# Lent places for the first tile's tokens and two weight chunks of an output projection

**Profile.** The page is one execution under the profiler, slowest core; times in us unless marked ns, Lnnn a source line. Parts: engine busy times, 40 slices in busy tenths (PEclk is TensorE's granted clock), DMA queues, the critical chain, the costliest instruction groups (busy, mean ns, idle before and its releaser), DMA issues. The chain is left out here.

```text
span 1088.3 us, 14384 instructions
## 1 busy us (share of the span) xinstructions
PE 1033.0 (95%) x5381; PEld 861.6 (79%) x5381; DVE 651.6 (60%) x1209; ACT 535.2 (49%) x915; POOL 177.4 (16%) x135
## 2 busy tenths in 40 slices
PE   8999999999999999999999999959999999999966
PEld 6998998897887689998656878748888888888722
DVE  4526755245654740003754136779999999999537
ACT  6634433314221532114544012268999999999522
POOL 0003221100000022200002100013223466422100
PEclk9999999999999999999999999959999999999988
DMA  9601111225000652104562001269999999999185
GB/s 315 204 1 66 49 39 39 97 92 213 1 1 0 230 176 98 39 20 178 218 262 79 1 39 58 78 235 420 420 419 418 393 398 417 403 401 377 53 327 189
DMA packets 55036, 203.06 MB, mean 187 GB/s; under 512 B 10550, under 2 KB 19247, under 8 KB 41399
## 3 DMA queue, kind: packets, MB, share of 16 engines
q1 hardware_dynamic: 44183, 181.61, 44.1%
q0 software_dynamic: 10784, 20.52, 5.2%
HBM read 189.52 MB, written 28.36 MB: 200 GB/s over the span
## 5 line engine op out<-in xcount | busy, mean ns | idle before, releaser
L510 PE MATMUL bank<-regA_r,regW_r 128*128 128x352 f32 (+1 forms) x456 | 149.4, 328 | 0.0
L509 PE MATMUL bank<-regA_r,regW_r 128*128 128x352 f32 (+1 forms) x456 | 149.3, 327 | 0.0
L1483 ACT ACTIVATE regY_r<-expert_w 128x1024 fp32r<-128x1024 f32 x105 | 109.5, 1063 | 4.7 <-DMA expert_w<-in_we 3.0
L347 POOL TENSOR_TENSOR regW_r<-regW,regW_r 128x1024 fp32r<-128x1024 f32 x19 | 47.6, 2508 | 355.1 <-ACT regW_r L334 355.1
L508 PE MATMUL bank<-expert_w_r,regS_r 128*128 128x512 f32 x256 | 103.6, 405 | 1.4 <-DVE regS_r L2236 1.4
L1483 ACT ACTIVATE regW_r<-expert_w 128x1024 fp32r<-128x1024 f32 x87 | 90.8, 1062 | 5.3 <-PE bank L510 2.9
L2218 DVE TENSOR_TENSOR expert_w_r<-expert_w,regY_r 128x1024 fp32r<-128x1024 f32 x74 | 88.8, 1214 | 0.0
L508 PE MATMUL bank<-regY_r,regW_r 128*128 128x352 f32 (+1 forms) x264 | 88.0, 333 | 0.5 <-ACT regB L1171 0.5
L509 PEld LDWEIGHTS bank<-regA_r,regW_r 128*128 128x128 f32 x456 | 86.4, 190 | 0.4
L510 PEld LDWEIGHTS bank<-regA_r,regW_r 128*128 128x128 f32 x456 | 86.0, 189 | 0.0
L1180 ACT ACTIVATE regS<-regX 128x1024 f32<-128x1024 f32 (+1 forms) x17 | 18.0, 1059 | 123.4 <-DVE regX L1820 123.4
(11 more groups left out here) (349 smaller groups left out, 2437.3 us busy)
## 6 DMA issues: line engine op xcount, KB each, us to landing
expert_w<-in_we SPq DMA_DIRECT2D x96, 1024.0 KB, 10.2
regY<-in_cache_mem_v SPq DMA_DIRECT2D x6, 1024.0 KB, 7.1
regW<-in_wbc SPq DMA_DIRECT2D x11, 512.0 KB, 3.5
regS<-in_x_prompt SPq DMA_DIRECT2D x8, 512.0 KB, 6.9
regX<-in_x_prompt SPq DMA_DIRECT2D x8, 512.0 KB, 6.5
regW<-in_wq SPq DMA_DIRECT2D x8, 512.0 KB, 3.6
regA<-in_kct SPq DMA_DIRECT2D x4, 1024.0 KB, 7.9
normed_tokens<-regS SPq DMA_DIRECT2D x8, 512.0 KB, 2.6
```

The lines of the kernel that those rows point to most:

```text
L347: eng.tensor_tensor(lo, raw, hi.bitcast(F32), ALU.subtract).then_inc(w_lo[name], 1)
L509: nc.tensor.matmul(out, stays[1], moves[0], start=False, stop=False)
L510: ins = nc.tensor.matmul(out, stays[0], moves[0], start=False, stop=last)
L1483: nc.scalar.activation(part_hi[u % HI], part_raw[n % RAW], ACT.Copy).then_inc(m_wh, 1)
```

**Old kernel.**

- time, median of 3 runs: 1086.43 us (1086.29 to 1087.43)
- profiled execution, its own time: 1090.14 us
- its span: 1088.3 us
- TensorE matmul busy: 1033.0 us, 95% of the span
- VectorE busy: 651.6 us, 60%
- ScalarE busy: 535.2 us, 49%
- mean granted TensorE clock: 0.975 of full speed

**Task.**

```python
p = rmsnorm(x, g_mix) @ w_in
a_u = jax.nn.gelu(p[..., OFF_AU:OFF_AV])
a_v = layernorm(jax.nn.gelu(p[..., OFF_AV:OFF_BB]), ln_a_g, ln_a_b)
y_a = chunk_gate(a_u, a_v, w_s, b_s)
z_b = p[..., OFF_BC:OFF_BX] * p[..., OFF_BX:OFF_CZ]
conv, new_conv = short_conv(z_b, conv_buf, w_conv)
y_b = p[..., OFF_BB:OFF_BC] * conv
y_c, new_pool = pool_mix(p[..., OFF_CZ:D_IN], pool_buf, start, w_pool, s_pool)
x = x + jnp.concatenate([y_a, y_b, y_c], axis=-1) @ w_out
x = x + cross_attn(rmsnorm(x, g_x), mem_k, mem_v, w_xq, w_xo)
x = x + hier_moe(rmsnorm(x, g_ffn), w_rg, b_rg, w_re, b_re, w_e1, w_e3, w_e2)
```

**Modification.** The first tile's hi tokens go into columns 5,120 to 6,143 of `regX` (`A0_hi`), the hi parts of the first two `O` chunks into columns 3,072 to 5,119. ScalarE rounds these two chunks before the copies of the third convolution's `C`, and rounds the first tile's tokens without waiting for the last projection's end. VectorE corrects the two chunks ahead of the third convolution and the first tile's tokens between its second and third output. Afterwards ScalarE copies the two hi chunks to their old places (`O_own`) for tiles 1 to 8. Residual tiles 0 to 2 are loaded earlier; tiles 3 to 8 wait also for the second tile's hi tokens and the first tile's sum.

```diff
-        regX = sb("regX", NT * D)
+        regX, regXr = region("regX", NT * D)
...
+        A0_hi = v3(regXr, 5 * D, KD, P)
+        O_own = [regYr[:, D * k:D * k + D] for k in range(2)]
...
-            chunk(("O", k), "v", raw, (regYr, D * k), D)
+            chunk(("O", k), "v", raw, (regXr, D * (3 + k)) if k < 2 else (regYr, D * k), D)
...
                         hi, lo = chunk_ready(("O", k))
+                        if t > 0 and k < 2:
+                            hi = O_own[k]
+                        tokens = A_hi[:, k, cols_of(t)] if t > 0 else A0_hi[:, k, :]
                         for h in range(2):
-                            product(ps[h][0:r, :], (A_hi[:, k, cols_of(t)], B_lo[:, k, cols_of(t)]),
+                            product(ps[h][0:r, :], (tokens, B_lo[:, k, cols_of(t)]),
...
             filled(sp, ("C", 2, 2))
             for k in range(4, 6):
                 o_load(k)
+            for t in range(3):
+                load(X[:, t], x_rows(t), s_xr[0])
...
             filled(sp, ("TP",))
             sp.wait_ge(s_outs, 16 * 6)
-            for t in range(NT):
+            sp.wait_ge(x_hi[0], 2)
+            emptied(sp, ("O1", 0, 1))
+            for t in range(3, NT):
                 load(X[0:rows_of(t), t], x_rows(t), s_xr[t // 3])
...
             columns_hi(10)
+            act.wait_ge(s_wo[0], 64)
+            for k in range(2):
+                hi_of(act, ("O", k))
             c_copies(2)
...
                 if t == 0:
-                    for c in range(3):
-                        filled(act, ("B", 2, c))
-                tokens_hi(0, t, B_f)
+                    nc.scalar.activation(A0_hi, B_f[:, :, cols_of(0)], ACT.Copy).then_inc(x_hi[0], 1)
+                else:
+                    tokens_hi(0, t, B_f)
 
             mixed_hi(0)
-            for k in range(KD):
+            for c in range(3):
+                filled(act, ("B", 2, c))
+            for k in range(2, KD):
                 act.wait_ge(s_wo[0 if k < 4 else 1 if k < 6 else 2], (64, 32, 32)[0 if k < 4 else 1 if k < 6 else 2])
                 hi_of(act, ("O", k))
+            for k in range(2):
+                nc.scalar.activation(O_own[k], chunk_at["O", k][2], ACT.Copy)
             mixed_hi(1)
...
-            def conv_out(j):
+            def conv_out(j, beside=None):
 
                 for c, (c0, cn) in enumerate(CHUNKS):
+                    if c == 2 and beside is not None:
+                        beside()
                     ps, sg = filled(dve, ("B", j, c))
...
             conv_out(1)
+            for k in range(2):
+                lo_of(nc.vector, "v", ("O", k))
             conv_in(2)
             conv_taps(2, (0, 1, 2))
             conv_end(2)
-            conv_out(2)
+
+            def first_lo():
+
+                dve.wait_ge(x_hi[0], 1)
+                c = cols_of(0)
+                tt(B_lo[:, :, c], B_f[:, :, c], A0_hi.bitcast(F32), ALU.subtract).then_inc(x_lo[0], 1)
+
+            conv_out(2, first_lo)
...
-            tokens_lo(0, 0, B_f, B_lo)
-            for k in range(KD):
+            for k in range(2, KD):
                 lo_of(nc.vector, "v", ("O", k))
             tokens_lo(0, 1, B_f, B_lo)
```

**Estimate beforehand.** TensorE was taken to set the time; removing its wait (3.2 us) and the low clock behind it (1.7) gives 4.9 us at most, taken as 4.6: 1086.4 - 4.6 = 1081.8 us, range 1080.4 to 1084.6.

**Effect.** About level: a run takes 0.46% less time than it did.

The changed kernel takes 1082.91 us (median of 9 runs, 1081.57 to 1084.78); the kernel before, run beside it, 1087.8 us (9 runs, 1085.09 to 1090.5). The ratio is 0.9954, interval 0.9942 to 0.9966: 5.0 us less of 1087.8, between 3.7 and 6.3.

The account below looks back on a forecast made before the run.

Parts of the forecast that it names:

- The 0.3 us set aside for slow first matmuls: At the output projection's start: first matmuls after the transposes may still be slow, so 4.6 us taken, 4.9 at most.
- One reading: TensorE before the change: busy from 200 us on except one hole between last convolution projection and output projection.
- the serial chain from ScalarE to VectorE: Before the output projection: rounding from 242.35 us, then corrections of 1.23 and 1.16 us; TensorE's 3.17 us wait goes.
- The low clock behind the hole: After TensorE's wait before the output projection: granted clock averages 0.83 over 10 us; removing it gains about 1.7 us.
- starve at the third chunk: Output projection, first tile: TensorE wants the third weight chunk at about 245.4 us; VectorE has corrected it at about 244.6.
- The second tile's tokens: Output projection: two added ScalarE copies delay these tokens, ready near 252.5 us; TensorE wants them near 253.5.
- The forecast's way to a slower kernel: Third convolution: extra chunk work delays its last output, TensorE stalls before the projection; about 1089 us; slower given 0.04.
- the later stages start from TensorE's end here, so the gain should pass through: After the output projection: the whole 4.6 us gain reaches the kernel's time, 1086.4 to 1081.8 us.
- the residual loads: Output projection stage: loads of tiles 3 to 8 wait for the first tile's sum, but are needed tens of microseconds later.

**Why the prediction was right in size and direction, and where a step failed.**

The forecast was 1081.8 us in 1080.4 to 1084.6; measured were 1082.91 us. As a difference it was 4.6 us, against 4.9 between the medians (1087.8 and 1082.91). The 0.3 us set aside for slow first matmuls did not arise: the second product follows the first by 0.32 us, and from there the step is 0.23 us, that of full clock. One reading was wrong, without weight for the sum: before the change TensorE is not busy from 200 us on but from 206.4 us on, behind five waits of 0.28 to 0.51 us, which the change leaves alone.

**The main cause is the serial chain from ScalarE to VectorE that no longer stands between the last projection and the output projection.** Before, TensorE waited 3.17 us while the first tokens and a weight chunk were rounded and corrected in places that had just come free. With both in lent places the first product follows the transposes after 0.46 us instead of 3.88 us: 3.42 us. The rest of the stage's 5.0 us, 1.60 us, is the low clock that used to follow the wait. Both places were needed to end it: with the tokens' place alone a wait of 2.09 us stayed (ratio 0.999), with the chunks' places alone one of 1.94 us (0.9975), with both none (0.9954).

**The low clock behind the hole was counted rightly.** The prediction took 1.7 us for it from the granted clock of 0.83 over 10 us; the first tile's products took 1.60 us less (12.61 to 11.01). The runs point to the idle time as its cause: with matmuls of no use put into the hole and the first product as late as before, the clock stayed at 1.00 and the tile took 11.01 us too. That is one execution, but the clock also fell in both profiles with the 3.17 us hole and behind a wait of 2.80 us, and not in the changed kernel, which has no wait there. The Trainium skill, in its page "TensorE: Matmul & The Clock Gate", section "Part 1: The HAM clock gate", knows two levels, 1.2 and 2.4 GHz, and lets activity release the lower one. The trace agrees: before, products of the same shape follow each other by 0.43 us behind the hole and by 0.23 us later.

**TensorE did not starve at the third chunk.** Forecast was a margin of 0.8 us. VectorE had the first of the remaining chunks by about 242.7 us (two in 2.36 us from 241.52 on), and TensorE, with 12 products ahead of it from 240.55 at 0.23 us each and a first step of 0.32, came to it at 243.40: a margin of 0.7 us. The second tile's tokens also were in time: corrected by about 250.3 us, wanted at 251.56.

**The work put ahead of the third convolution held up nothing.** The forecast's way to a slower kernel, at 1089 us, was that two chunks' rounding and correction would delay the last convolution outputs. ScalarE waited 1.01 us for the weights there, but the convolution's last output (240.29 against 242.27 us) came earlier by just the 2.0 us by which the whole stage lay earlier in that execution.

**The step that failed is "the later stages start from TensorE's end here, so the gain should pass through".** That was taken for granted; the residual loads were looked at only for tiles 3 to 8, as a possible cost. In fact the gain passes on only because the change loads tiles 0 to 2 early. Before, VectorE waited 7.59 us for them unnoticed, and the first tile's normed tokens were ready 26 us after the transposes, while TensorE came for them after 27.4. The shortened stage comes for them after 22.4 us. The timeline of the kernel before, the residual sum, the normed tokens and TensorE's transposes of them:

```profile
263.61 1.29 DVE L1820 TENSOR_TENSOR regX<-regX,bank 128x512 f32<-128x512 f32 x2 [7.59 <-DMA regX<-in_x_prompt]
...
267.47 0.75 DVE L1605 TENSOR_SCALAR regS<-regX,stat 128x1024 f32<-128x1024 f32 x1
...
269.44 1.03 PE L485 MATMUL bank<-cst,regS 128*128 128x128 f32 x8
```

and of the changed kernel, the last two of these:

```profile
255.39 0.75 DVE L1621 TENSOR_SCALAR regS<-regX,stat 128x1024 f32<-128x1024 f32 x1
...
262.45 1.03 PE L487 MATMUL bank<-cst,regS 128*128 128x128 f32 x8
```

With the loads put back to their old time and all else changed, TensorE waited 2.80 us there, the clock fell behind it, and the kernel took as long as before (ratio 1.0, 0.9988 to 1.0012). The early loads alone had done nothing (1.0, 0.9987 to 1.0012). The sum came out because the diff held that part, not because the prediction counted it: there it was luck.

**What to carry to other kernels.**

When operands wait for a place rather than for data, look for a dead region that can hold just the first of them: two chunks and one tile were enough to cover the rest, because VectorE needs 1.16 us a chunk and TensorE about 1.4. Before counting a removed wait, look at what the bottleneck engine meets next and how much slack is there: a wait of 7.6 us on VectorE cost nothing as long as TensorE came late, and cost most of the gain once it came early. Compare two profiles inside the changed stage, from one common instruction to another, as here 8.3 us of span difference held 3.3 us that did not arise in the changed stage.

**What the runs showed of the hardware.**

The clock fell after waits of about 2 us in one kernel and not in another: after 1.94 us it did (granted 0.83 in the 10 us behind), after 2.09 us it did not (1.00). Even a wait of 1.31 us between narrow transposes at 92 us, which is the same in all seven kernels of this case, was followed by 0.83 over 90 to 100 us in three profiles and by 1.00 in four. The three have the last transposes in front of the output projection at 242.01 to 242.07 us, the four at 240.03 to 240.94; so that stretch of low clock is the larger part of the 2.0 us by which the profiles of before and after differ ahead of the change. Behind this 1.31 us wait the low clock is thus a matter of the execution. For the two holes of about 2 us, with one profile of each kernel, that is likely but not shown. In both profiles with the hole of 3.17 us, and in that with 2.80 us, the clock fell. The Trainium skill, in the same section of its page "TensorE: Matmul & The Clock Gate" ("Part 1: The HAM clock gate"), says of the monitor behind the clock that its window is "free-running — it doesn't reset when your kernel starts", and takes from that why the moment of the rise varies. No run here shows that window itself; the differing outcomes after the equal wait would fit it.
